# Decode rows' mLSTM work in the index-query projection, sixteen output groups in the decode search, five row buffers

### Which function is being tuned?

```python
def mlstm_chunk(carry, xs):              # decode rows: a chunk of one token, 4 heads
    C, n, m = carry                      # C (rows, heads, 256, 128)
    q, k, v, ig, lf = xs
    ...
    num = a[..., None] * einsum('bhvd,bhtd->bhtv', C, q) + einsum('bhts,bhsv->bhtv', s, v)
    den = a * einsum('bhd,bhtd->bht', n, q) + sum(s, axis=-1)
    h = num / maximum(abs(den), exp(-m_t))[..., None]
    C_new = a_end[..., None, None] * C + einsum('bhs,bhsv,bhsd->bhvd', w, v, k)
    n_new = a_end[..., None] * n + einsum('bhs,bhsd->bhd', w, k)

def dsa_sample(...):                     # decode rows: best 256 of 16385 keys, then attention
    scores = indexer_scores(qi, ki_all, wi)
    _, idx = lax.top_k(scores, topk)
    ...                                  # gather those rows of the paged cache
    return sparse_attend(q, kg, vg, valid)

def merge(x, att_o, p, h_ml, ml_norm_w, w_out):
    a = att_o * silu(p['az'])
    hn = h_ml * rsqrt(mean(h_ml * h_ml) + eps) * ml_norm_w
    mo = hn * sigmoid(p['mo']) * silu(p['mz'])
    return x + concatenate([a, mo]) @ w_out        # then a final RMSNorm
```

### What was edited?

The decode rows' decay factors, states and normed hidden values are computed in stage `a` instead of stage `c`: their loads and stores, and the work of all engines. The search takes a group of the output projection in steps 1 to 3 and 5 to 17. A fifth buffer for rows is added, and the work areas are laid out anew. The bodies of the moved functions are the same as before, apart from banks and one wait.

```diff
 # stage a, SyncE
                     def a_sync(e, w):
                         vb_in.then_inc(e.dma_start(out=acc[:, 0, 0:512], in_=valid.partition_broadcast(128)), 16)
+                        st_in.then_inc(e.dma_start(out=NS, in_=st_n), 16)
...
+                        cs_in.then_inc(e.dma_start(out=CS, in_=st_C.rearrange("s h (a p) d -> p (s h a) d", p=128)), 16)
...
+                        w.wait_ge(ns_w, 1)
+                        s_out.then_inc(e.dma_start(out=ns_out, in_=NS), 16)
+                        for q in range(2):
+                            w.wait_ge(cs_w, 2 * q + 2)
+                            st_cs.then_inc(e.dma_start(out=Cs_out..., in_=CS[:, 16 * q:16 * q + 16, :]), 16)
+                        w.wait_ge(cn_w2, 12)
+                        c_out.then_inc(e.dma_start(out=C_out.rearrange("h (a p) d -> p h a d", p=128), in_=Cn), 16)
 # stage a, GpSimd
+                        def read_state(s_):
+                            w.wait_ge(cs_in, 16)
+                            w.wait_ge(qb_w, 2 * s_ + 1)
+                            w.wait_ge(cq_w, s_)
+                            cq_p.then_inc(e.tensor_tensor(hrows(ctmp), hrows(CS[:, s_ * 8:(s_ + 1) * 8, :]), QB[...], op=ALU.mult))
+                        def new_state(s_):
+                            w.wait_ge(qb_w, 8)
+                            w.wait_ge(cq_w, 4)
+                            w.wait_ge(dv_w, 1)
+                            ...                       # three tensor_tensor of 128x1024
                         for u in range(40 + NWU):
...
+                            if 6 <= u < 10:
+                                read_state(u - 6)
+                            if u in (11, 12):
+                                new_state(2 * u - 22)
+                                new_state(2 * u - 21)
 # stage a, TensorE
                         for u in range(8):
...
+                            if u == 0:
+                                for c in range(8):
+                                    ins = e.transpose(PBH[7][:, c * 4:c * 4 + 4], MVd[:, c * 128:(c + 1) * 128], ident[0:4, 0:4])
+                                vt_mm.then_inc(ins)
+                                w.wait_ge(sel_w, 4)
+                            if u < 4:
+                                spread(2 * u)
+                                spread(2 * u + 1)
+                            if u == 4:
+                                w.wait_ge(rr_w, 1)
+                                w.wait_ge(qb_w, 8)
+                                rr_mm.then_inc(e.matmul(PB[5][:, 0:80], lhsT=ones4f[:], rhs=Rr[...], start=True, stop=True))
+                                w.wait_ge(vt_w, 1)
+                            if 4 <= u < 7:
+                                for n in range(4 * (u - 4), 4 * (u - 4) + 4):
+                                    state_turn(n)
+                        w.wait_ge(cn_w2, 12)
+                        w.wait_ge(h2_w, 1)
+                        hn_mm.then_inc(e.matmul(PB[2][:, 0:32], lhsT=onesf[:], rhs=H2[...], start=True, stop=True))
+                        w.wait_ge(scb_w, 1)
+                        w.wait_ge(tot_w, 1)
 # stage a, VectorE: (u, k) is block and pass
+                                if (u, k) == (0, 0):
+                                    decay()
+                                if (u, k) == (0, 1):
+                                    ...               # Sel
+                                if (u, k) == (0, 2):
+                                    factors()
+                                if (u, k) == (1, 0):
+                                    decay2()
+                                if (u, k) in ((1, 2), (2, 2), (3, 2)):
+                                    read_state(u - 1)
+                                if (u, k) == (2, 0):
+                                    factors2()
+                                if (u, k) == (3, 0):
+                                    new_n()
+                                if (u, k) == (4, 1):
+                                    read_state(3)
+                                if (u, k) == (5, 0):
+                                    weighted_values()
+                                if (u, k) == (5, 2):
+                                    hidden()
...
+                        norm_sum()
                         for m in range(9):
...
+                                    if m == 1:
+                                        hidden_out()
+                                    if m == 6:
+                                        w.wait_ge(c_out, 32)
                                     evac(e, w, 0, m - 1)
                         evac(e, w, 0, 8)
+                        w.wait_ge(cs_w, 4)
+                        w.wait_ge(st_cs, 32)
                         select(e, w, 0, True)
 # stage c
-                yt = [KIT[:].bitcast(F32), f32(44032, 2048), big[:, 24576:28672].bitcast(F32), f32(25600, 2048)]
+                yt = [KIT[:].bitcast(F32), f32(44032, 2048), big[:, 24576:28672].bitcast(F32), f32(25600, 2048), f32(29696, 2048)]
-                GROUP_AT = {1: 0, 2: 1, 3: 2, 6: 3, 7: 4, 8: 5, 12: 6, 13: 7, 14: 8}
+                GROUP_AT = {1: 0, 2: 1, 3: 2, 5: 3, 6: 4, 7: 5, 8: 6, 9: 7, 10: 8, 11: 9, 12: 10, 13: 11, 14: 12, 15: 13, 16: 14, 17: 15}
 # c_sync
-                    cs_in.then_inc(e.dma_start(out=CS, in_=st_C...), 16)
...
                     load(3)
+                    load(4)
                     for t in ORDER:
...
-                        if t + 4 < 9:
-                            load(t + 4)
+                        if t + NY < 9:
+                            load(t + NY)
 # c_gpsimd
-                    for s_ in range(4):
-                        read_state(s_)
-                    for s_ in range(4):
-                        new_state(s_)
-                    w.wait_ge(st_cs, 32)
+                    w.wait_ge(kT_mm, 32)
 # c_tensor: the moved parts leave the search, then
-                    for n in range(11, 18):
+                    for n in range(18, 22):
                         group(n)
                     turn(0)
-                    group(18)
+                    group(22)
...
 # c_scalar
-                    for t in range(4):
+                    for t in range(5):
                         square(t)
...
 # c_vector, in the search
-                        if k == 1:
-                            weighted_values()
-                        if 9 <= k < 13:
-                            read_state(k - 9)
-                        if k == 13:
-                            hidden()
-                        if k == 15:
-                            norm_sum()
-                        if k == 17:
-                            hidden_out()
 # c_vector, after it
                     id_w.then_inc(...)
-                    add(10)
+                    scale(0)
+                    add(17)
+                    scale(1)
+                    add(18)
```

More of the change, by code:

```diff
@@ L1264, in own_mm, with spread, state_turn @@
                                 pj_mm.then_inc(ins)
+                        def spread(n):
+                            w.wait_ge(qb_w, n - 1)
+                            sp_mm.then_inc(e.matmul(PB[5 + n % 2], lhsT=Sel[:, n // 2, :], rhs=(MQS[:] if n % 2 == 0 else MKd[:]), start=True, stop=True))
+                        def state_turn(n):
+                            h, k = n // 3, n % 3
+                            w.wait_ge(cn_w2, n - 1)
+                            if k < 2:
+                                ct_mm.then_inc(e.matmul(PB[2 + 5 * (n % 2)][:, 0:128], lhsT=Cst[:, h, k * 128:(k + 1) * 128], rhs=identf[:], start=True, stop=True))
+                            else:
+                                ct_mm.then_inc(e.matmul(PB[2 + 5 * (n % 2)][0:1, 0:128], lhsT=Cst[:, h, 256:257], rhs=identf[:], start=True, stop=True))
                         for hh in range(4):
@@ L1311, in own_out, with spread, state_turn @@
                             ev_a.then_inc(e.activation(stg[:, v % 3, t0:t0 + cnt], b, AF.Silu if u < 32 else AF.Sigmoid))
-                        w.wait_ge(vb_w, 1)
+                        def spread(n):
+                            w.wait_ge(sp_mm, n + 1)
+                            if n % 2 == 0:
+                                qb_w.then_inc(e.copy(QB[:, n // 2, :], PB[5]))
+                            else:
+                                qb_w.then_inc(e.copy(KB[:, n // 2, :], PB[6]))
+                        def state_turn(n):
+                            h, k = n // 3, n % 3
+                            w.wait_ge(ct_mm, n + 1)
+                            if k < 2:
+                                cn_w2.then_inc(e.copy(Cn[:, h, k, :], PB[2 + 5 * (n % 2)][:, 0:128]))
+                            else:
+                                cn_w2.then_inc(e.copy(nrow[:, h, :], PB[2 + 5 * (n % 2)][0:1, 0:128]))
+                        w.wait_ge(vb_w, 1)
+                        w.wait_ge(g1_w, 2)
```

(99 more changed lines are left out.)

317 lines of the change are left out of this document (98 added, 219 removed).

### What did one profiled run look like?

One profiled execution on the slowest core, in us unless ns is written; L12 is line 12 of the kernel. 1 busy time (PEld: TensorE's weight loads), 2 busy tenths in 40 slices (PEclk: granted clock), 3 DMA queues, 4 the chain that ended last, 5 costly groups with the idle time before them and its releaser, 6 DMA issues.

```text
span 1713.5 us, 26989 instructions; the slowest of 8 cores (1699.3 to 1713.5 us)
## 1 busy us (share of the span) xinstructions
PE 1478.6 (86%) x9445; PEld 757.6 (44%) x9549; DVE 986.6 (58%) x1481; ACT 759.0 (44%) x1250; POOL 181.1 (11%) x186
## 2 busy tenths in 40 slices
PE   1698899999999999699999999948889999845697
PEld 1454455555555555364444445412224445522343
DVE  2522544445444432235579899788889963537754
ACT  2513342334334220004466666658887777600132
POOL 1000000000000000000000132200031210103440
PEclk9999899999999999799999999969999999966799
DMA  8981213232222114542234444150017203391282
GB/s 194 206 190 33 74 55 92 70 102 69 68 71 77 36 36 118 100 72 42 49 57 80 87 101 110 44 154 1 1 20 129 50 1 77 108 204 34 62 221 100
DMA packets 71365, 145.35 MB, mean 85 GB/s; under 512 B 29961, under 2 KB 47529, under 8 KB 62134
## 3 DMA queue, kind: packets, MB, share of 16 engines
q0 software_dynamic: 11760, 50.01, 17.9%
q1 hardware_dynamic: 59474, 93.62, 17.6%
HBM read 163.41 MB, written 30.20 MB: 113 GB/s over the span
## 4 chain that ended last, share of the span: by engine, by line
PE 45%; ACT 5%; DMA 4%; DVE 3%; issue 2%; POOL 0%; ACTq 0%; DVEq 0%; POOLq 0%; SPq 0%
PE ps L1262 18%; PE ps L1094 5%; PE ps L1827 5%; PE ps L1425 3%; PE ps L1415 3%; ACT ar L1116 3%; PE ps L1416 3%; PE ps L1424 3%; DMA big<-xk 2%; PE ps L1107 2%; DMA big<-scr_a 1%; PE ps L1394 1%; DVE ar L2121 1%; PE ps L1273 1%; DVE sw L2141 1%
## 5 line engine op out<-in xcount | busy, mean ns | idle before, releaser
L1116 ACT ACTIVATE ar<-ps 128x1024 bf16<-128x1024 f32 x252 | 256.9, 1023 | 192.5 <-PE ps L1094 190.1
L1262 PE MATMUL ps<-big 128*128 128x352 bf16 (+1 forms) x1920 | 315.3, 309 | 0.0
L535 PE MATMUL ps<-W_mv,hT 128*128 128x512 bf16 x987 | 232.9, 388 | 2.1 <-issue 0.2
L1262 PEld LDWEIGHTS ps<-big 128*128 128x128 bf16 x1920 | 170.1, 97 | 129.4 <-issue 57.5
L1463 ACT ACTIVATE ar<-ps 128x512 bf16<-128x512 f32 x288 | 171.7, 598 | 78.5 <-PE ps L1416 74.3
L1165 DVE TENSOR_SCALAR_CACHE_REDUCE ar<-ar,TH 128x4096 bf16<-128x4096 f32 (+2 forms) x54 | 203.4, 3767 | 5.0 <-DVE TH L1169 0.6
L535 PEld LDWEIGHTS ps<-W_mv,hT 128*128 128x128 bf16 x1024 | 101.8, 100 | 113.4 <-issue 10.5
L1094 PE MATMUL ps<-KIT,ar 64*128 64x512 bf16 x576 | 113.6, 390 | 24.3 <-ACT ar L1116 23.2
L1415 PE MATMUL ps<-QT,big 128*128 128x512 bf16 x288 | 110.5, 384 | 17.8 <-DMA big<-scr_a 15.3
L535 PE MATMUL ps<-W_mk,hT 128*128 128x512 bf16 x501 | 113.8, 379 | 0.6
L1425 PE MATMUL ps<-ar,ones_bf 128*128 128x512 bf16 x288 | 109.1, 379 | 3.6 <-ACT ar L1470 1.7
(11 more groups left out here) (415 smaller groups left out, 2066.3 us busy)
## 6 DMA issues: line engine op xcount, KB each, us to landing
big<-xk SPq DMA_DIRECT2D x30, 1024.0 KB, 7.2
big<-w_own POOLq DMA_DIRECT2D x40, 512.0 KB, 5.5
big<-w_out POOLq DMA_DIRECT2D x3, 2048.0 KB, 34.7
W_mq<-xk SPq DMA_DIRECT2D x4, 1024.0 KB, 17.2
W_mv<-w_mv POOLq DMA_DIRECT2D x2, 2048.0 KB, 26.5
scr_h<-hT SPq DMA_DIRECT2D x8, 512.0 KB, 5.4
big<-scr_h SPq DMA_DIRECT2D x4, 1024.0 KB, 12.2
ar<-scr_m SPq DMA_DIRECT2D x16, 256.0 KB, 3.6
```

What stands on the lines that cost most here:

```text
L535: ins = e.matmul(out, lhsT=hT[:, c, hslot(s), :], rhs=wt[:, c, :], start=(c == 0), stop=(c == NCH - 1))
L1116: relu_a.then_inc(e.activation(Rb[:, R % 8, :, :], PS[:, b:b + 2, :], AF.Relu))
L1262: ins = e.matmul(bank_of(job)[:, 0:n], lhsT=Wu[:, u % NWU, c, :], rhs=hT2[:, c, t0:t0 + n], start=(c == 0), stop=(c == NCH - 1))
```

### How long did it take before?

| | us |
|---|---|
| median of 3 runs (lowest, highest) | 1719.33 (1717.13, 1721.55) |
| profiled execution: time, span of its slowest core | 1715.05, 1713.5 |
| spans of the eight cores | 1699.3 to 1713.5 |
| TensorE busy | 1478.6 (86%) |
| VectorE busy | 986.6 (58%) |
| ScalarE busy | 759.0 (44%) |
| GpSimd busy | 181.1 (11%) |
| granted clock, mean of each core | 0.950 to 0.956 |

### Did it help?

The edit saved 1.5% of the run time.

The kernel became faster by 1.5%: the ratio to the kernel before is 0.985, 95% interval 0.9822 to 0.9877. Of the median 1719.3 us that is 26 us, about 1694; the profiled execution took 1694.70 us, another 1692.45. Some executions of both kernels, more of the changed one's, had one die at a lower clock; they are left out, which is why the ratio and not a raw median is given.

A forecast was written before the change was run, and what follows sets the result against it. It took TensorE to bind the projection and a VectorE, TensorE, VectorE chain with filler the decode search; 1719.3 - 31 at the end + 16 in the projection gave 1704 us, range 1689 to 1717.

The forecast's parts named there:

- 31 us less at the end: Decode search and what follows it: 18 us earlier in the search plus 13 us after it.
- 16 more in the projection of the index queries: Index-query projection: some 10 us of added TensorE work and about 6 us of waits.
- the search's gain: Decode search: 8 us from the state load and 10 from the filler, 18 us earlier.
- the state load: Load of the 2 MB of states beside the rows load before the search's fifth step; removal gives about 8 us.
- the filler: Filler in the search's chain: 14 later steps take 72 us, 62 without it, so 10 us less.
- 13 of the 24 us of seven fewer groups behind the search: After the search: seven groups fewer, 24 us; sixteen gathers and the rows loads come to bind, so 13 count.
- rows' loads would bind as well: After the search: rows loads bind beside the sixteen gathers, so 13 of 24 us are counted.
- 10 for TensorE's added work: Projection: eight spreads at 0.6 us and twelve state turns at about 0.35 with copy waits, some 10 us.
- 6 for waits: Projection: VectorE waits for GpSimd's multiplies, hidden-value operations collide, squares' sum precedes first pair; about 6 us.
- The strongest way to the other side: Late state load stops TensorE another 15 us in the projection, gathers swallow the later gain: about 1732 us; slower 0.10.

### Why the kernel became faster by 26 us where 15 were forecast

The forecast was 1704 us from 1719.3: 31 us less at the end, 16 more in the projection of the index queries. Measured was about 1694, inside the stated 1689 to 1717. The direction and both signs held; the term that was too small is the search.

**The main cause: the decode rows' mLSTM work left the decode search.** In the kernel before, GpSimd multiplied the mLSTM states while VectorE bisected, and VectorE's threshold operation on four elements took 690 ns on the mean, the comparison 997 ns. After, they take 163 and 696 ns. From its first count to the matmuls that place the chosen keys the search takes 79.5 us instead of 105.9. With the work moved and nine groups in the search as before, it takes 79.0 us and the kernel 0.9892 of before. With the sixteen groups alone and the mLSTM work left in place it takes 109.9 us and the kernel 0.9947. An estimate from the mean lengths of VectorE's three slowed operations, 18 of each, puts 18 us on them (5.4 for the comparison, 9.5 and 3.1 for the two that move the threshold). The rest was VectorE's own moved work, above all the four hidden-value operations, and waits; no run separates these shares.

The two halves of the change help each other. By the stretches, the move alone saves 12 us and the groups alone 8, both together 25.5. With the mLSTM work still there the seven further groups cost the search 4.0 us, without it 0.5.

**Mis-sized: the search's gain, forecast as 18 us, measured as 26.4.** Two parts of it were wrong in opposite directions.

- Eight us were put down to the state load, because a rows load took 36.66 us in the trace that was read. That was the slowest core only. There the fifth step of the search took 14.3 us; on six of the other cores it took 4.0, on one 5.7, and after the change it takes 3.6 on all. On the mean of the cores it fell by 1.9 us, and not by 8. With the states' 2 MB loaded again at the old place in the changed kernel, the rows' load took 21.4 instead of 10.3 us on one core, and the search 78.9 us, no more than without; but there the states landed within 11.3 us on every core, where on the slowest core of before they had taken 27.0. So that run doesn't show what a late landing costs. On the core that had it, it was some 10 us, and that core set the time of its execution, 4.0 us above the next.
- Ten us were given to the filler, 72 us for the later steps and 62 after the change. Measured on the mean of the cores, the stretch from the sixth count to the eighteenth and last took 70.4 us and then 46.9, so 23.5 less. The forecast took this stretch for fourteen steps of 5.2 us. It is twelve, of 5.9. It charged a step with a group 3.5 us for the matmuls and 0.56 for the count's, 4.1 in all; steps measured 3.6, and it added 4 us for the low clock. So its 62 us were 15 too many, by this estimate: 8 for two steps, 6 for the 0.5 us in each of twelve and the 4 for the clock, less 3 for the wait told below. Nor is the stretch even: one step alone took 15.2 us, the one with the four hidden-value operations, 0.69 to 2.38 us each beside GpSimd, on top of slowed threshold and comparison operations. VectorE in the timeline of the kernel before, core 2, three of the four:

```profile
1581.91 1.93 DVE L2049 TENSOR_TENSOR H<-VT,SCB 128x32 f32<-128x32 f32 x1
1583.94 1.75 DVE L2050 TENSOR_TENSOR HS<-HS,H 128x32 f32<-128x32 f32 x1
1585.79 2.38 DVE L2051 TENSOR_TENSOR H<-HS 128x32 f32<-128x32 f32 x1
```

**Not forecast: a wait for weights in the search.** With sixteen groups between the counts the tenth needs the last quarter of the output weights, which the nine of before did not. Its step takes 6.5 us on the mean of the cores instead of 3.6; on the slowest core TensorE stood for 3.03 us and the group behind the stand took 5.30 instead of 3.47.

**Not forecast: 3.5 us ahead of the search.** The stretch from the first index pair to the first count fell from 730.7 to 727.2 us. It stayed at 730.6 with the groups alone and was 727.3 with the move alone, so it belongs to the move. In all six measured kernels that have the move it lies between 727.2 and 729.2. Of the 3.5 us, 2.5 are in the last few operations: from VectorE's last maximum of the scores to the first count all cores took 6.6 to 7.4 us before and 4.4 after. There TensorE no longer computes for the mLSTM in between. Where the other 1.0 comes from stays open.

**Right: 13 of the 24 us of seven fewer groups behind the search, since gathers bind.** Measured 13.3. That gathers would bind was argued from their issue times; for the number 13 no working was given, so its closeness is luck. Between placing the keys and the last row's key transposes three groups fewer stand, 10.7 us of matmuls, and the stretch went from 39.0 to 39.7 us; behind the transposes four groups fewer stand, and that stretch fell from 43.2 to 29.2. With the eight gathers of value rows left out the first stretch fell to 31.7. The fear behind it, that rows' loads would bind as well, is not borne out: with four buffers of rows instead of five the two stretches took 68.8 us together, with five 68.9. The fifth buffer's load even delayed the last output weights: they landed after 50.3 us instead of 47.6.

**Right in the sum, wrong in its shares: 16 us more in the projection.** Measured 17.7. The forecast had 10 for TensorE's added work and 6 for waits, the collision of the hidden values with GpSimd among them. The collision alone is 9.1: with GpSimd's new states held back until the hidden values are done, the projection takes 77.1 instead of 86.2 us and the kernel 0.9811 of before (0.9783 to 0.984, against 0.985, 0.9822 to 0.9877, with the whole change as it was). The other 8.6 us, TensorE's added work and small waits, were not separated. The four operations took 10.4 us from first start to last end instead of 1.1. TensorE, with two banks to fill, stood for 6.5 us of them and then needed 4.48 us for sixteen matmuls that took about 2.4 in a whole block of 48 in 7.14. The change took the collision out of the search, where it stretched these four operations and threshold or comparison operations around six counts, and put it down once more in the projection.

**The strongest way to the other side** to a slower kernel had the state load late in the projection and the gain behind the search swallowed whole by the gathers, 1732 us. Of this, the gathers swallowed the gain of three groups of seven. The projection grew by 17.7 us and not by 31, and its one long stand of TensorE came from the collision.

### What carries over to other kernels?

Before moving work off a critical chain, look for what it does to the chain's own operations beside what it takes itself: here the filler made four-element operations four times as long, and by the estimate above the slowed operations were 18 of the 26 us that the search gained. At its new place look for the same pair again; one wait that orders GpSimd behind four short VectorE operations took 9.1 us off the projection, and about 7 off the kernel, by ratios whose intervals overlap. Read a wait on several cores before giving it a term of the sum, and count the steps of a stretch in the trace. Where work is pulled forward, as the output groups here, look up when its inputs land.

### What did the runs show of the hardware?

**VectorE beside GpSimd.** What was slowed in the search and in the projection has two inputs in SBUF: operations of 32 elements per partition, 0.18 to 0.21 us otherwise, took 1.75 to 4.02, the length of one or two of GpSimd's operations on the states, which took 1.9 to 2.4 us each. What reads PSUM was not slowed, nor was the reduction with its one input: the bank-emptying casts of 352 columns took 0.53 us in either case, the reduction of counts 0.69. In the Trainium skill, the page SBUF — State Buffer, section "Who interferes with whom", says that a VectorE instruction with two SBUF inputs contends with a GpSimd instruction that reads SBUF, one with a single SBUF input outside the faster two-port modes does not, and the order of issue decides which of the two is blocked. The traces agree on each of these operations.

A third kind was slowed ahead of the search: a multiply of a 4x4 tile by a column of scalars, 0.22 us otherwise, took 2.15 to 2.37 on four of the eight cores of the kernel before, beside GpSimd's first multiply of the states, and 1.50 beside the longer memset of the kernel with half of the gathers.

**TensorE's clock after a stand.** One 5 us window per line in the projection of the kernel after, core 1 (length; TensorE's busy us; granted clock, DMA share, GB/s):

```profile
775.00:780.00 5.00, 4.81 (x33) 1.00 0.61 108
780.00:785.00 5.00, 1.29 (x9) 0.83 0.00 0
785.00:790.00 5.00, 2.17 (x9) 0.50 0.13 41
790.00:795.00 5.00, 4.83 (x22) 0.64 0.70 181
795.00:800.00 5.00, 5.00 (x36) 1.00 0.47 93
```

The granted clock is 0.50, the lower of its two levels (1.2 of 2.4 GHz), when work comes back after the stand, and 1.00 again later. The same shows in the search: with sixteen groups most of them take 3.47 us, with nine, spaced by steps without one, the first of each run takes 4.8 to 6.2. In one such run of groups (core 3) the granted clock was 0.50 from 1533 to 1536 us, where its first group begins, and 1.00 from 1540 to 1547, in the two groups behind it. Against that, a step without a group is shorter by only some 0.5 us. So the seven further groups cost the search half a microsecond in all (79.0 to 79.5), the wait for the output weights included.

**Gathers.** Timeline of GpSimd, kernel after, core 1 (start, length, operation). An indirect gather is issued in 0.94 us, some in 2.3 to 2.9 (on all cores 2.0 to 2.9):

```profile
1619.66 2.54 POOL L1939 DMA_INDIRECT ar<-cv,i  x1 [0.27 <-issue]
1622.46 0.94 POOL L1938 DMA_INDIRECT ar<-ck,i  x1 [0.27 <-issue]
1623.68 2.35 POOL L1939 DMA_INDIRECT ar<-cv,i  x1 [0.27 <-issue]
```

Each core has five long ones of sixteen. All forty began while VectorE was scaling a tile of rows, an operation of 2.35 us with two SBUF inputs, which the changed kernel starts right behind the search, and ended 0.8 to 0.9 us after it; no short one did. The one at 1622.46 began before the scaling at 1622.86 and was issued in 0.94 us:

```profile
1619.01 2.35 DVE L2102 SCALAR_TENSOR_TENSOR ar<-ar,sq 128x2048 f32<-128x2048 f32 x1
...
1622.86 2.35 DVE L2102 SCALAR_TENSOR_TENSOR big<-big,sq,ar 128x2048 f32<-128x2048 f32 x1
```

By an estimate from these lengths the five cost 8 us of the stretch in which the gathers bind. That the scaling is the cause was not tested, nor whether the gathers would end sooner with the scaling put behind them.
